# Decoder step on one core: the meta rows' transposes moved behind the first group of the second token tile, and the head's copies shared out anew

## The diff under test

The two transposes of the meta rows leave the start of the head. They now stand behind group 4, the first of the second prompt tile, and go to bank 0, once its copy is done, in place of bank 5. The counts that the copies wait for follow: groups 0 to 4 are one sooner, and the meta rows are the sixth. VectorE copies 0, 1, 4, the meta rows, 6 and 7, and, new, sample copy 9, behind the first four low tiles; ScalarE has one copy less. The short run of products that keeps TensorE busy ahead of the sample rows moves from bank 0 to bank 1 and waits for copy 1. ScalarE's waits ahead of the high tiles are set anew.

```diff
--- before.py
+++ after.py
@@ -265,16 +265,16 @@
         sums = [x[:].rearrange("p a c -> p (a c)")[:, 0:2 * ZBUF].rearrange("p (a c) -> p a c", a=2)
                 for x in (ta, tb)]
         SAMPLES, METAS = 8, 12
-        X_ACT = (2, 3, 5, 8, 9, 10, 11)
-        X_DVE = (12, 0, 1, 4, 6, 7)
-        LAST_DVE = (4, None, 6, 7)
+        X_ACT = (2, 3, 5, 8, 10, 11)
+        X_DVE = (0, 1, 4, 12, 6, 7, 9)
+        LAST_DVE = (12, 9, 6, 7)
 
         def copy_of(j):
 
             if j == METAS:
                 out = h[:, :, 0:META].rearrange("p (a b) t -> p a b t", b=2)
-                src = bank[5][:, 0:256].rearrange("p (b t a) -> p a b t", b=2, a=8)
-                return out, src, 1
+                src = bank[0][:, 0:256].rearrange("p (b t a) -> p a b t", b=2, a=8)
+                return out, src, 6
             if j >= SAMPLES:
                 c = j - SAMPLES
                 out = h[:, 4 * c:4 * c + 4, META + SEQ:T]
@@ -282,7 +282,7 @@
                 return out, src, 10 + c % 2
             t, kg = j // 4, j % 4
             out = h[:, 4 * kg:4 * kg + 4, META + P * t:META + P * t + P]
-            return out, bank[j][:].rearrange("p (k c) -> p k c", k=4), j + 2
+            return out, bank[j][:].rearrange("p (k c) -> p k c", k=4), j + (1 if j < 5 else 2)
 
         Y_ROWS = ((META, P), (META + P, P), (META + SEQ, SAMP))
 
@@ -581,10 +581,6 @@
 
             pe.wait_ge(gain_in, 16)
             pe.transpose(bank[4][:, 0:16], vecs_in[0:16, :], ident[0:16, 0:16]).then_inc(gain_turned, 1)
-            pe.wait_ge(x_in[3], 16)
-            for k in range(2):
-                last = pe.transpose(bank[5][:, k * P:(k + 1) * P], x_rows[3][:, k * P:(k + 1) * P], ident[:])
-            last.then_inc(x_turned, 1)
 
             for t in range(2):
                 pe.wait_ge(x_in[t], 16)
@@ -593,14 +589,19 @@
                     if j == 4:
                         pe.wait_ge(gain_done, 1)
                     if j == 5:
-                        wait_x_copied(METAS)
+                        wait_x_copied(0)
+                        pe.wait_ge(x_in[3], 16)
+                        for k in range(2):
+                            last = pe.transpose(bank[0][:, k * P:(k + 1) * P], x_rows[3][:, k * P:(k + 1) * P],
+                                                ident[:])
+                        last.then_inc(x_turned, 1)
                     for k in range(4):
                         last = pe.transpose(bank[j][:, k * P:(k + 1) * P],
                                             x_rows[t][:, (4 * kg + k) * P:(4 * kg + k + 1) * P], ident[:])
                     last.then_inc(x_turned, 1)
 
-            wait_x_copied(0)
-            keep_busy(PRODUCTS_THEN, 0)
+            wait_x_copied(1)
+            keep_busy(PRODUCTS_THEN, 1)
             pe.wait_ge(x_in[2], 16)
             for g in range(2):
 
@@ -610,7 +611,7 @@
                                         x_rows[2][:, (4 * g + k) * P:(4 * g + k + 1) * P], ident[:])
                 last.then_inc(x_turned, 1)
 
-            wait_x_copied(1)
+            wait_x_copied(METAS)
 
             def ffn_block(n, first_token, norm=None, between=None, between_ups=None):
 
@@ -867,14 +868,20 @@
             split(0)
             act.wait_ge(gain_done, 1)
             for n in range(4):
-                copy_x(SAMPLES + n)
                 if n:
+                    if SAMPLES + n in X_ACT:
+                        copy_x(SAMPLES + n)
                     split(n)
+                else:
+                    copy_x(SAMPLES)
                 if LAST_DVE[n] is not None:
 
                     act.wait_ge(x_copied, X_DVE.index(LAST_DVE[n]) + 1)
 
-                act.wait_ge(x_copied_act, X_ACT.index(SAMPLES + n) + 1)
+                if SAMPLES + n in X_ACT:
+                    act.wait_ge(x_copied_act, X_ACT.index(SAMPLES + n) + 1)
+                if n == 1:
+                    act.wait_ge(x_copied_act, X_ACT.index(5) + 1)
                 for k in range(4 * n, 4 * n + 4):
                     hi_of_tile(0, G_FFN1, k)
 
@@ -1175,13 +1182,15 @@
                 dve.tensor_tensor(dst, two[:, :, 0], two[:, :, 1], ALU.add).then_inc(pick_done, 1)
             dve.wait_ge(gain_turned, 1)
             dve.tensor_copy(vecs[:, 0:16], bank[4][:, 0:16]).then_inc(gain_done, 1)
-            for j in X_DVE:
+            for j in X_DVE[:-1]:
                 copy_x(j)
             split(0)
             dve.wait_ge(gain_done, 1)
             for n in range(4):
                 for k in range(4 * n, 4 * n + 4):
                     lo_of_tile(0, G_FFN1, k)
+                if n == 0:
+                    copy_x(X_DVE[-1])
                 if n < 3:
                     split(n + 1)
```

## The computation

```python
def _layer(x, ...):
    h = x + 0.5 * _swiglu(_rmsnorm(x, norm_ffn1), w1g, w1u, w1d)      # width 5632
    u = _rmsnorm(h, norm_mix)
    b_gate, c_gate, v, z_pool, g_conv, g_pool = jnp.split(u @ w_in, SPLITS, axis=-1)
    conv_y, conv_state = _short_conv(c_gate * v, conv_buf, conv_w)
    y_conv = (b_gate * conv_y) @ w_conv_out
    pooled, pool_state = _multiscale_pool(z_pool, pool_buf, pos)
    y_pool = jnp.einsum('blgc,gcd->blgd', pooled, w_pool_group).reshape(b, L, D_MODEL) * pool_scale
    merged = jax.nn.sigmoid(g_conv) * y_conv + jax.nn.sigmoid(g_pool) * y_pool
    h = h + merged @ w_o
    h = h + 0.5 * _swiglu(_rmsnorm(h, norm_ffn2), w2g, w2u, w2d)
    return h, conv_state, pool_state
```

## Baseline

| | us |
|---|---|
| median of 3 runs (2772.26 to 2773.45) | 2773.3 |
| profiled execution, its own time | 2772.29 |
| its span | 2770.4 |
| PE busy | 2755.7 (99%) |
| DVE busy | 1537.5 (55%) |
| ACT busy | 1030.7 (37%) |

### Profiler output for the unedited kernel

One profiled execution on the slowest core, in us unless ns is written; L12 is line 12 of the kernel. 1 busy time (PEld: TensorE's weight loads), 2 busy tenths in 40 slices (PEclk: granted clock), 3 DMA queues, 4 the chain that ended last, 5 costly groups with the idle time before them and its releaser, 6 DMA issues.

```text
span 2770.4 us, 47661 instructions
## 1 busy us (share of the span) xinstructions
PE 2755.7 (99%) x18710; PEld 2752.9 (99%) x18710; DVE 1537.5 (55%) x2164; ACT 1030.7 (37%) x1273; POOL 13.0 (0%) x37
## 2 busy tenths in 40 slices
PE   9999999999999999999999999999999999999998
PEld 9999999999999999999999999999999999999998
DVE  6555455554555585555555555575555555555555
ACT  5333333333333453333333334363333333333334
POOL 0000000000000000000000000000000000000000
PEclk9999999999999999999999999999999999999999
DMA  6444444444444445444444444454444444444443
GB/s 202 145 148 144 144 143 146 144 145 140 149 145 144 137 139 152 152 151 144 159 137 160 152 150 144 151 159 153 152 151 151 151 151 151 151 151 151 151 151 106
DMA packets 348037, 412.28 MB, mean 149 GB/s; under 512 B 13023, under 2 KB 283615, under 8 KB 347686
## 3 DMA queue, kind: packets, MB, share of 16 engines
q1 hardware_dynamic: 347248, 410.10, 46.8%
q0 software_dynamic: 560, 1.32, 0.2%
q10 hardware_dynamic: 176, 0.14, 0.0%
HBM read 408.42 MB, written 3.32 MB: 149 GB/s over the span
## 4 chain that ended last, share of the span: by engine, by line
PE 98%; ACT 1%; issue 0%; DMA 0%; DVE 0%; ACTq 0%; DVEq 0%
PE bank L477 33%; PE bank L478 33%; PE bank L479 32%; DMA acc<-in_meta_tokens 0%; ACT tb L821 0%; PE bank L598 0%; PE bank L762 0%; ACT w_hi L778 0%; ACT h L840 0%; DVE h L1245 0%; PE bank L736 0%; DVE w_lo L1064 0%; PE bank L550 0%; PE bank L657 0%; DVE ssum L1134 0%
## 5 line engine op out<-in xcount | busy, mean ns | idle before, releaser
L1064 DVE TENSOR_TENSOR w_lo<-raw,w_hi 128x1024 fp32r<-128x1024 f32 x772 | 943.3, 1225 | 1022.5 <-ACT w_hi L778 1021.9
L477 PE MATMUL bank<-xn_hi,w_hi 128*128 128x320 f32 (+2 forms) x4224 | 1314.7, 311 | 1.5 <-DVE xn_lo L1120 1.5
L778 ACT ACTIVATE w_hi<-raw 128x1024 fp32r<-128x1024 f32 x772 | 815.6, 1059 | 1330.6 <-PE bank L479 1329.7
L479 PE MATMUL bank<-xn_hi,w_lo 128*128 128x320 f32 (+2 forms) x4224 | 1305.1, 309 | 0.0
L478 PE MATMUL bank<-xn_lo,w_hi 128*128 128x320 f32 (+2 forms) x4224 | 1304.4, 309 | 0.0
L477 PEld LDWEIGHTS bank<-xn_hi,w_hi 128*128 128x128 f32 x4224 | 793.1, 188 | 1.8 <-issue 1.8
L478 PEld LDWEIGHTS bank<-xn_lo,w_hi 128*128 128x128 f32 x4224 | 792.6, 188 | 0.0
L479 PEld LDWEIGHTS bank<-xn_hi,w_lo 128*128 128x128 f32 x4224 | 792.5, 188 | 0.0
L479 PE MATMUL bank<-hid_hi,w_lo 128*128 128x320 f32 (+1 forms) x1952 | 606.7, 311 | 0.0
L478 PE MATMUL bank<-hid_lo,w_hi 128*128 128x320 f32 (+1 forms) x1952 | 605.0, 310 | 0.0
L477 PE MATMUL bank<-hid_hi,w_hi 128*128 128x320 f32 (+1 forms) x1952 | 599.0, 307 | 0.4 <-issue 0.4
(11 more groups left out here) (118 smaller groups left out, 468.4 us busy)
## 6 DMA issues: line engine op xcount, KB each, us to landing
raw<-in_w_ffn_gate SPq DMA_DIRECT2D x176, 512.0 KB, 3.5
raw<-in_w_ffn_up SPq DMA_DIRECT2D x176, 512.0 KB, 3.5
raw<-in_w_ffn_down SPq DMA_DIRECT2D x176, 512.0 KB, 3.6
raw<-in_w_in SPq DMA_DIRECT2D x176, 512.0 KB, 3.5
raw<-in_w_conv_out SPq DMA_DIRECT2D x32, 512.0 KB, 3.8
raw<-in_w_o SPq DMA_DIRECT2D x32, 512.0 KB, 3.7
acc<-in_x_prompt SPq DMA_DIRECT2D x2, 1024.0 KB, 6.2
raw<-in_w_pool_group SPq DMA_DIRECT2D x4, 512.0 KB, 4.2
```

The lines of the kernel that those rows point to most:

```text
L477: pe.matmul(out, slot_hi(n, col, col + P), hi, start=start, stop=False)
L479: return pe.matmul(out, slot_lo(n, col, col + P), hi, start=False, stop=stop)
L778: act.activation(slot_hi(n), raw[:, n % RAW, :], ACT.Copy).then_inc(hi_done, 1)
L1064: dve.tensor_tensor(slot_lo(n), raw[:, n % RAW, :], slot_hi(n).bitcast(F32), ALU.subtract).then_inc(lo_done, 1)
```

## Expected

TensorE was taken to bound the kernel from the first product at 17.24 us on, so only that start could move. Transposes ending about 2.5 us sooner gave 2773.3 - 2.5 = 2770.8 us, range 2769.3 to 2773.0 us.

## Measured

Run time stayed within half a per cent, down by 0.14%.

The changed kernel takes 2769.35 us (median of 19 runs, 2768.93 to 2770.22) against 2773.3 us before (19 runs, 2772.26 to 2774.12): 3.95 us less, a ratio of 0.9986 with an interval of 0.998 to 0.9992. The profiled execution took 2770.22 us with a span of 2768.0 us; it is the longest of the 19, while the profiled one of before, with 2772.29 us, is among the shortest. The two traces therefore lie only 2.1 us apart in time, and part of the gain has to be looked for outside this pair.

What follows compares the result with a forecast made beforehand.

Steps and rivals of the forecast that it cites:

- TensorE bounds the kernel from its first product on: From the first product at 17.24 us to the end, TensorE is busy 99%; the change can only move that start.
- When the rows land: Head: first prompt tile there at about 5.8 us, second near 8.7 us, sample rows near 11.4 us.
- The clock in the remaining transposes: Head, from near 8.7 us: 18 transposes at half speed take 18 x 0.167 = 3.0 us, ending at 11.7 us.
- main case: Head at half speed again: last of these transposes ends at 11.7 instead of 14.16 us, a gain of about 2.5 us.
- The case at full clock: Head: the sample rows' landing would be the bound, first product at 13.9 us, a gain of 3.3 us.
- The head before: Old kernel: PE idle until meta rows landed at 8.82 us, last transposes ended at 14.16 us, first product at 17.24 us.
- The copies shared out anew are off the path: ScalarE gets one copy less, VectorE one more behind the first four tiles, where they have slack; no size given.
- The way to the other side: First tile lands no sooner than meta rows; meta and sample copies delay VectorE's splits 0.4 us each; about 2774 us.

## Review

### Why the prediction was right, and why its size was too small

The main cause: the first prompt tile had landed at about 6 us but was not touched until the meta rows were there at 8.9 us, and behind the idle stretch between, TensorE ran at half its clock. The new order starts the 16 transposes of that tile at 6.05 us. This takes them out of the work behind 8.9 us and has the 18 that remain run at full clock. With the new order alone the kernel took 2769.28 us, the same as the whole change with 2769.35 us, against 2773.3 us before (2773.53 us beside the run with the order alone).

**TensorE bounds the kernel from its first product on: right.** The first product moved from 17.24 to 14.36 us, by 2.88 us, and the last 20 transposes of the kernel, from 2760.33 to 2757.43 us, by 2.90 us. Nothing of the head's gain was given back in between.

**When the rows land: right.** The prediction put the two prompt tiles at 5.8 and 8.7 us and the sample rows at 11.4 us, by transfer times of the trace before. They were there at 6.05, 8.9 and about 11.7 us.

**The clock in the remaining transposes: a step that missed, worth about 0.4 us.** The prediction laid its main case on half speed again, 18 transposes at 0.167 us, 3.0 us in all, with the first product 2.5 us sooner, at 14.74 us. They took 2.18 us, from 8.94 to 11.12 us, at a granted clock of 1.00, and the first product came at 14.36 us: with the idle stretch cut from 3.3 us to one of 0.32 us and one of about 0.9 us the clock never fell. The case at full clock, with a gain of 3.3 us and the sample rows' landing as the bound, was in the text as the other bound and is the one that came about (2.88 us in the pair of traces; the landing was 0.3 us later than reckoned). The price of 0.167 us was also no price of half speed: it was read from a stretch with a mean clock of 0.58, while at 0.50 the kernel before started 10 transposes in 2 us, 0.2 us each, by which 18 take 3.6 us.

On the two levels of the clock, the Trainium skill, "TensorE: Matmul & The Clock Gate", Part 1, has the array at 1.2 GHz when idle or cold and at 2.4 GHz when warm. The trace of before agrees: it shows the granted clock at 0.50 from 9 to 11 us, behind an idle stretch of 3.3 us, and matmuls of up to 422 ns there against 273 ns later.

**What the clock and the early tile are worth apart.** With the old order kept and seven idle products put into the gap, which cut the idle stretch to 1.50 us, the kernel took 2771.18 us: 2.35 us less than before. The new order gained 1.9 us more (2769.28 us). Taken the other way round, the early tile without the clock (the changed kernel with no products at its start, its first 20 transposes at 421 ns or more) had its first product at 15.08 us. That is 0.72 us behind the changed kernel, and 2.2 or 3.1 us ahead of the two traces of the kernel before. The two parts overlap, so neither has a share of the gain of its own: transposes done early no longer hold up the chain when the clock is low.

**The head before: sized too small, by the one trace; this is the larger miss, about 1.1 us.** The prediction took 5.3 us for the 34 transposes behind the meta rows, and subtracted its gain from the median time. But that trace was of one of the faster executions (2772.29 us against a median of 2773.3 us). Profiled again, the same kernel needed 5.54 us for 32 of them in place of 4.61 us, and its first product came at 18.14 us; with nothing changed but one copy's engine, which left the median where it was (2773.61 us), they took 5.97 us and the first product came at 18.69 us. In these two executions TensorE's 18 matmuls from 1.5 to 5.7 us ran at half speed to the last, and the clock rose only at 13.6 and 14.6 us. In the first trace it had risen at 4.9 us, fell at 8.3 us and was back at 11.7 us. A first product at about 18.3 us fits the median of before; this is an estimate: 2773.3 us, less the 1.9 us by which the time of an execution exceeds its span, less the 2753.1 us from first product to the end of the span that these traces show (2753.0 to 2753.2 us). By this estimate the sum closes: 2.5 us predicted, 1.1 us from the head before (18.3 against 17.24 us) and 0.4 us from the clock are 4.0 us, and 3.95 us were measured. The spread of the times says the same: before, they range over 2.2 us (2772.24 to 2774.44), with the idle stretch filled over 0.44 us (2771.06 to 2771.50).

That the result still lies in the predicted range, 0.05 us above its lower end of 2769.3 us, is partly luck: the largest gain of the prediction's sum was 3.3 us, to 2770.0 us, and no term of it led further down.

The Trainium skill, "TensorE: Matmul & The Clock Gate", Part 1, states that the number of slow matmuls varies from run to run for one kernel. Here it does, as the two traces of the kernel before show. The same part of the Trainium skill also warns that the records of the clock's changes are unreliable. In three traces here the granted clock reads 1.00 over transposes of 418 to 421 ns; in each of them the first entry on the clock is the rise that ends these, so the column says nothing of the time ahead of it.

**The copies shared out anew are off the path: right.** By itself this part gave 2773.61 us against 2773.53 us beside it, and leaving it out cost nothing (2769.28 us). The meta rows' place gave nothing that shows either: with it kept, but the first tile made to wait for the meta rows' landing, the kernel took 2773.1 us, with the first product at 17.28 us.

**The way to the other side did not come about.** It needed a first tile that lands no sooner than the meta rows. It landed at 6.05 us and they at 9.1 us, 3.1 us later.

### What to carry to other kernels

Before a long chain of work starts, ask of each transfer when it landed and when its data was first touched: a tile that waits behind a later one costs its own work, and the idle time that it could have filled can also cost the clock of what comes after. Read that clock from the durations of equal instructions (273 ns against 418 ns here), not only from the column of the granted clock, and read them from the first matmul of the program on. And where an effect is some microseconds of a head, one profile of before may be a lucky one: set its own time beside the median first, and profile twice.

### What the runs showed of the hardware

- Behind an idle stretch of 2.9 to 3.4 us near the start of the program, TensorE's transposes ran at half speed in all four traces that have one; with that stretch cut to 1.50 us by added products, or to 0.9 us by the new order, they ran at full speed. In two of the four the clock had risen at 4.9 us and fell at 8.3 us, and was back at 11.7 us. In the other two, one of them of the same program, 18 matmuls at its start, from 1.5 to 5.7 us, had not raised it, and it rose at 13.6 and 14.6 us. The kernel without its first products, with one small transpose ahead of the first tile, also began it at half speed, and its clock rose at 10.5 us.
- With 9 products fewer at the start of TensorE's program (18 matmuls in the trace) the kernel took 2787.67 us instead of 2769.35 us, though its first product was only 0.72 us later. TensorE waited for 11.1 us in 7 waits with no releaser. Six of them, 10.8 us, are three pairs of 1.6 to 2.0 us each, some 120 us apart, one pair where each turn of a four-turn loop passes to the next; the granted clock fell behind each pair. Instruction packets rose from 34 to 61, all of the rise in that stage. That the loop's code came to lie otherwise and had to be loaded again on each turn is argued from these numbers, and no run moved the code alone. "Runtime: NRT & Kernel Launch", Instruction fetch mechanics, in the Trainium skill, states that a taken branch whose target is not in what was fetched stalls the engine. The rows agree with it, and do not prove it.
